# Input-projection columns paired by channel block, with the convolution's taps behind each pair

**Profiler page.** One profiled execution on the slowest core, in us unless ns is written; L12 is line 12 of the kernel. 1 busy time (PEld: TensorE's weight loads), 2 busy tenths in 40 slices (PEclk: granted clock), 3 DMA queues, 4 the chain that ended last, 5 costly groups with the idle time before them and its releaser, 6 DMA issues.

```text
span 1310.8 us, 15792 instructions
## 1 busy us (share of the span) xinstructions
PE 1282.5 (98%) x6218; PEld 1083.0 (83%) x6219; DVE 1002.6 (76%) x1054; ACT 805.0 (61%) x822; POOL 154.5 (12%) x173
## 2 busy tenths in 40 slices
PE   7999999999999999999999999999999999999996
PEld 7997888888888997887788888888888888888885
DVE  5997533333336798789988889889888888888895
ACT  6583433322234575568777777777777777777772
POOL 1581200000001474310000000000000000000120
PEclk9999999999999999999999999999999999999998
DMA  9335796334242125599999999999999999999991
GB/s 306 116 115 185 293 410 211 128 128 128 97 140 76 66 68 203 177 404 389 392 396 388 393 396 386 376 392 384 389 370 387 392 364 394 385 369 376 392 388 55
DMA packets 180704, 373.73 MB, mean 285 GB/s; under 512 B 7172, under 2 KB 60868, under 8 KB 180630
## 3 DMA queue, kind: packets, MB, share of 16 engines
q1 hardware_dynamic: 169062, 336.31, 70.5%
q0 software_dynamic: 9344, 34.26, 6.8%
q10 hardware_dynamic: 2224, 2.18, 0.5%
HBM read 345.89 MB, written 26.82 MB: 284 GB/s over the span
## 4 chain that ended last, share of the span: by engine, by line
PE 91%; DVE 4%; DMA 3%; ACT 2%; issue 1%; SPq 0%; ACTq 0%; DVEq 0%
PE ps L356 28%; PE ps L358 28%; PE ps L357 28%; PE ps L1816 2%; DVE w_lo L333 2%; PE ps L1615 1%; DMA raw<-in_moe_w_down 1%; DMA raw<-in_moe_w_gate 1%; ACT w_hi L685 1%; PE ps L1496 1%; PE ps L1566 1%; DMA ext<-in_norm_mix 0%; PE ps L1762 0%; PE ps L1647 0%; PE ps L1523 0%
## 5 line engine op out<-in xcount | busy, mean ns | idle before, releaser
L333 DVE TENSOR_TENSOR w_lo<-raw,w_hi 128x2048 fp32r<-128x2048 f32 x306 | 698.9, 2290 | 129.7 <-ACT w_hi L685 75.4
L685 ACT ACTIVATE w_hi<-raw 128x2048 fp32r<-128x2048 f32 x264 | 505.9, 1918 | 146.1 <-PE ps L358 126.9
L356 PE MATMUL ps<-w_hi,xT_hi 128*128 128x512 f32 x704 | 279.8, 397 | 0.5 <-DVE xT_lo L1127 0.5
L358 PE MATMUL ps<-w_hi,xT_lo 128*128 128x512 f32 x704 | 274.9, 390 | 0.0
L357 PE MATMUL ps<-w_lo,xT_hi 128*128 128x512 f32 x704 | 274.2, 389 | 0.0
L358 PEld LDWEIGHTS ps<-w_hi,xT_lo 128*128 128x128 f32 x704 | 132.1, 188 | 28.7
L356 PEld LDWEIGHTS ps<-w_hi,xT_hi 128*128 128x128 f32 x704 | 132.2, 188 | 26.5 <-DVE xT_lo L1127 0.7
L357 PEld LDWEIGHTS ps<-w_lo,xT_hi 128*128 128x128 f32 x704 | 132.4, 188 | 26.1
L356 PE MATMUL ps<-w_hi,a_hi 128*128 128x512 f32 x360 | 141.5, 393 | 0.0
L358 PE MATMUL ps<-w_hi,a_lo 128*128 128x512 f32 x360 | 140.3, 390 | 0.0
L357 PE MATMUL ps<-w_lo,a_hi 128*128 128x512 f32 x360 | 140.1, 389 | 0.0
(11 more groups left out here) (209 smaller groups left out, 1495.3 us busy)
## 6 DMA issues: line engine op xcount, KB each, us to landing
raw<-in_moe_w_down SPq DMA_DIRECT2D x88, 1024.0 KB, 8.2
raw<-in_moe_w_gate SPq DMA_DIRECT2D x80, 1024.0 KB, 8.2
raw<-in_moe_w_up SPq DMA_DIRECT2D x80, 1024.0 KB, 8.2
x_rows<-ext POOLq DMA_DIRECT2D x6, 2048.0 KB, 25.4
raw<-in_w_in SPq DMA_DIRECT2D x11, 1024.0 KB, 7.6
raw<-in_dense_w_gate SPq DMA_DIRECT2D x11, 1024.0 KB, 5.5
raw<-in_dense_w_up SPq DMA_DIRECT2D x11, 1024.0 KB, 5.3
raw<-in_dense_w_down SPq DMA_DIRECT2D x11, 1024.0 KB, 5.8
```

The lines of the kernel that those rows point to most:

```text
L333: dve.tensor_tensor(slot(w_lo, s), slot(raw, s), slot(w_hi, s).bitcast(F32), ALU.subtract)\
L356: pe.matmul(out, lh, rh, start=start, stop=False)
L358: return pe.matmul(out, ll, rh, start=False, stop=stop)
L685: act.activation(slot(w_hi, s), slot(raw, s), ACT.Copy).then_inc(hi_ready[s], 1)
```

**Old kernel.**

- time, median of 3 runs: 1315.68 us (1314.94 to 1316.39)
- profiled execution: span from first to last instruction: 1310.8 us (it has no other time on record)
- TensorE busy: 1282.5 us, 98% of the span
- VectorE, ScalarE, GpSimd busy: 1002.6, 805.0, 154.5 us
- mean granted TensorE clock: 0.997 of full speed
- chain that ended last: TensorE 91%, VectorE 4%, DMA 3%, ScalarE 2%

**Task.**

```python
def mixer_layer(x, conv_hist, pool_hist, pos0, norm_g, w_in, conv_w, conv_b, ln_g, ln_b, pool_w, pool_scale, w_out):
    h = rms_norm(x, norm_g)
    u = jnp.einsum('bld,de->ble', h, w_in)
    a = u[..., :CONV_CH] * jax.nn.sigmoid(u[..., CONV_CH:2 * CONV_CH])
    c, new_conv = conv_group(conv_hist, a, conv_w, conv_b, ln_g, ln_b)   # 31 taps by channel, layer norm, silu
    z, new_pool = pool_group(pool_hist, u[..., 2 * CONV_CH:], pos0, pool_w, pool_scale)
    mix = jnp.einsum('ble,ed->bld', jnp.concatenate([c, z], axis=-1), w_out)
    return x + mix, new_conv, new_pool
...
def trunk(x, conv_hist, pool_hist, pos0, weights):
    for l in range(DEPTH):
        x, nc, npl = mixer_layer(...)
        h = rms_norm(x, norm_ffn[l])
        if l % 2 == 0:
            x = x + swiglu(h, dense_w_gate[j], dense_w_up[j], dense_w_down[j])
        else:
            x = x + moe_swiglu(h, router_w[j], router_b[j], moe_w_gate[j], moe_w_up[j], moe_w_down[j])
    return rms_norm(x, norm_final), jnp.stack(new_conv), jnp.stack(new_pool)
```

**Patch.** The columns of `w_in` are permuted on the host once, ahead of the launch, into the order a0 b0 a1 b1 p0 to p3 a2 b2 a3 b3, so the six tiles are loaded in order. The taps of channel block 0 (sample and prompt together) start when the first pair is gated, those of block 1 follow, and the later blocks go two at a time. The low parts of the last four input tiles move from VectorE to GpSimd. The PSUM places of the taps and of the layer norm change, and the prompt's convolution output goes into the first weight slot of `raw` (`y_prompt`), so that the queue of loads waits for the third low part of the convolution (`c_lo`) before it goes on; ScalarE copies the prompt's first two blocks out ahead of the sample's. The diagonal products no longer wait for `conv_a_done`, and the idle products before and after `turn_back(0)` are gone.

```diff
@@ -43,10 +43,9 @@
 NPRM = C_CW + LAYERS * TAPS * NCB
 
 
-WIN_TILES = [0, 2, 4, 5, 1, 3]
 WIN_SLOT = [[0, 1, 2, 3, 4, 5], [0, 1, 2, 3, 5, 4]]
 WIN_BANK = [0, 1, 6, 7] * 3
-A_BLK, B_BLK, P_BLK = [0, 1, 8, 9], [2, 3, 10, 11], [4, 5, 6, 7]
+A_BLK, B_BLK, P_BLK = [0, 2, 8, 10], [1, 3, 9, 11], [4, 5, 6, 7]
 WOUT_TILES = [2, 3, 0, 1]
 WOUT_SLOT = [0, 1, 4, 5]
 
@@ -59,8 +58,7 @@
 TB_ORDER = [2, 0, 1]
 OUT_BANK = [2, 4, 0]
 Y_BANK = [6, 4, 0]
-LN_BANK = [3, 2, 3]
-LN_ROWS = 1024
+LN_BANK = [5, 3, 2]
 LOGIT_ORDER = [0, 1, 2]
 LOGIT_BANK = [0, 6, 7]
 PLACE = [TB_ORDER.index(tb) for tb in range(NTB)]
...
@@ -159,6 +156,7 @@
         stage_p = [place("stage_p0", CH, offset=s0 + 3584), place("stage_p1", CH, offset=s0)]
         stage_c = place("stage_c", 4 * CH, offset=at["raw"] + 2 * TILE * 4)
 
+        y_prompt = place("y_prompt", NCB * SEQ, offset=at["raw"])
         prm_rows = place("prm_rows", 3 * P, offset=at["w_lo"] + 5 * TILE * 4)
 
         diag = [place("diag2", 32 * P, offset=at["w_hi"] + 2 * TILE * 4),
@@ -240,20 +238,25 @@
         def streams(ap):
             return ap.rearrange("p (s t) -> p s t", t=DSEQ)
 
+        def sample_psum(c):
+            return ps[:, 3 if c < 2 else 5, (c % 2) * P:(c % 2 + 1) * P]
+
+        def prompt_psum(c):
+            return (ps[:, 3, SEQ:2 * SEQ], ps[:, 4, 0:SEQ], ps[:, 2, 0:SEQ], ps[:, 2, SEQ:2 * SEQ])[c]
...
@@ -575,7 +578,7 @@
                     sp.dma_start(gbc, GAINS[0].to_broadcast([P, D])).then_inc(S["gain_loaded"], 16)
             for l in range(LAYERS):
                 w = a["w_in"][l].rearrange("(k p) n -> p k n", p=P)
-                for s, t in zip(WIN_SLOT[l], WIN_TILES):
+                for t, s in enumerate(WIN_SLOT[l]):
                     if l == 0 and s == 0:
                         for m in range(2):
                             sp.dma_start(block_of(raw, 0, m), w[:, :, t * 256 + m * P:t * 256 + (m + 1) * P])\
@@ -598,6 +601,7 @@
                 else:
                     for kind in ("g0", "g1"):
                         sp_expert_tile(sp, MAIN[0], 0, kind)
+                sp.wait_ge(S["c_lo"], NTB * (l + 1))
                 if l == 0:
                     sp_dense(sp, dense)
 
@@ -747,25 +751,25 @@
                     act.wait_ge(S["prm_turned"], 1)
                     act.activation(prm[:, :], ps[:, 6, 0:NPRM], ACT.Copy).then_inc(S["prm_ready"], 1)
                     act.wait_ge(S["prm_ready"], 1)
-                for s in WIN_SLOT[l][2:4]:
-                    make_hi(act, s, GEN_WIN[l][s])
                 for c in range(NCB):
                     act.wait_ge(S["hist_turned"], NCB * l + c + 1)
                     act.activation(c_sample(c, 0, CHIST), ps[:, 2 + c, 0:240].rearrange("p (s t) -> p s t", t=CHIST),
                                    ACT.Copy).then_inc(S["hist_ready"], 1)
                     act.activation(p_sample(c, 0, PHIST), ps[:, 2 + c, 240:360].rearrange("p (s t) -> p s t", t=PHIST),
                                    ACT.Copy).then_inc(S["hist_ready"], 1)
+                make_hi(act, WIN_SLOT[l][2], GEN_WIN[l][WIN_SLOT[l][2]])
+
                 def sigmoid(c):
                     act.wait_ge(S["blk_done"], 12 * l + B_BLK[c] + 1)
                     if 4 * l + c:
                         act.wait_ge(S["gated"], 4 * l + c)
                     act.activation(sgm[:, :], ps[:, WIN_BANK[B_BLK[c]], 0:TOK], ACT.Sigmoid)\
                        .then_inc(S["sig_done"], 1)
-
+                sigmoid(0)
+                make_hi(act, WIN_SLOT[l][3], GEN_WIN[l][WIN_SLOT[l][3]])
+                sigmoid(1)
                 make_hi(act, WIN_SLOT[l][4], GEN_WIN[l][WIN_SLOT[l][4]])
-                sigmoid(0)
                 make_hi(act, WIN_SLOT[l][5], GEN_WIN[l][WIN_SLOT[l][5]])
-                sigmoid(1)
 
                 def copy_state(i):
                     act.wait_ge(S["st_turned"], NST * l + i + 1)
@@ -835,10 +839,15 @@
                 make_hi(act, WOUT_SLOT[2], GEN_WOUT[l][2])
                 make_hi(act, WOUT_SLOT[3], GEN_WOUT[l][3])
 
+                def prompt_y(c):
+                    return act.activation(y_prompt[:, c * SEQ:(c + 1) * SEQ], prompt_psum(c), ACT.Identity, bias=bias(c))
                 act.wait_ge(S["conv_a_done"], l + 1)
+                act.wait_ge(lo_ready[WOUT_SLOT[0]], GEN_WOUT[l][0] + 1)
+                prompt_y(0)
+                prompt_y(1)
                 act.wait_ge(S["pe_conv_done"], 2 * l + 2)
                 for c in range(NCB):
-                    ins = act.activation(y_sb(0, c), ps[:, 3, c * P:(c + 1) * P], ACT.Identity, bias=bias(c))
+                    ins = act.activation(y_sb(0, c), sample_psum(c), ACT.Identity, bias=bias(c))
                 ins.then_inc(S["y_ready"], 1)
                 for g in range(NCB):
                     act.wait_ge(S["z_done"], 4 * l + g + 1)
@@ -852,17 +861,8 @@
                         act_ffn_tile(act, dense, "gu"[i], 0)
                     else:
                         expert_hi(act, MAIN[0], i)
-                act.wait_ge(S["y_blk"], NTB * l + 1)
-                act.activation(ext[:, LN_ROWS:LN_ROWS + SEQ], ps[:, 4, 0:SEQ], ACT.Identity, bias=bias(0))
-
-                def prompt_y(c):
-                    o = LN_ROWS + c * SEQ
-                    src = ps[:, 5, 0:SEQ] if c == 3 else ps[:, 2, (c - 1) * SEQ:c * SEQ]
-                    return act.activation(ext[:, o:o + SEQ], src, ACT.Identity, bias=bias(c))
-                act.wait_ge(S["conv_step"], CONV_STEPS * l + PAIR_STEPS)
-                prompt_y(1)
+                act.wait_ge(S["conv_step"], CONV_STEPS * (l + 1))
                 prompt_y(2)
-                act.wait_ge(S["conv_step"], CONV_STEPS * (l + 1))
                 prompt_y(3).then_inc(S["y_ready"], 1)
                 act_square(act, n + 1, 0)
                 normalize(1)
...
@@ -1215,29 +1214,26 @@
                     dve_hT(n, 2, (0,))
                     dve_hT(n, 1, (1,))
                     dve_hT(n, 2, (1,))
-                for s in WIN_SLOT[l][2:5]:
-                    make_lo(dve, s, GEN_WIN[l][s])
                 gated(l, 0)
+                dve.wait_ge(S["gated"], 4 * l + 1)
+                dve.wait_ge(S["hist_ready"], 2 * NCB * (l + 1))
+                conv(l, (0, True, 0, 10), (0, False, 0, 10))
                 gated(l, 1)
-
                 dve.wait_ge(S["gated"], 4 * l + 2)
-                dve.wait_ge(S["hist_ready"], 2 * NCB * (l + 1))
-                conv(l, (0, True, 0, TAPS), (1, True, 0, TAPS), (0, False, 0, TAPS))
+                conv(l, (0, True, 10, TAPS), (0, False, 10, TAPS))
+                conv(l, (1, True, 0, TAPS), (1, False, 0, TAPS))
                 dve.wait_ge(S["conv_step"], steps[0])
                 dve.sem_inc(S["conv_a_done"], 1)
-
-                dve.wait_ge(S["st_copied"], NST * l + 2)
-                conv(l, (1, False, 0, 3))
                 gated(l, 2)
                 dve.wait_ge(S["gated"], 4 * l + 3)
-                conv(l, (1, False, 3, 7), (2, False, 0, 4))
+                dve.wait_ge(S["st_copied"], NST * l + 2)
+                conv(l, (2, False, 0, 4))
                 gated(l, 3)
                 dve.wait_ge(S["gated"], 4 * l + 4)
-                dve.wait_ge(S["st_copied"], NST * l + NPST)
-                three = lambda t, n: conv(l, (1, False, 7 + t, 7 + t + n), (2, False, 4 + t, 4 + t + n), (3, False, t, t + n))
-                three(0, 14)
+                two = lambda t, n: conv(l, (2, False, 4 + t, 4 + t + n), (3, False, t, t + n))
+                two(0, 19)
                 moments(l, 0)
-                three(14, 1)
+                two(19, 2)
                 shift(l, 0)
                 for g in range(NCB):
                     dve.wait_ge(S["z_hi"], 4 * l + g + 1)
@@ -1246,10 +1242,9 @@
                                              scalar=prm[:, C_PS + 4 * l + g:C_PS + 4 * l + g + 1],
                                              in1=a_hi[:, o:o + TOK].bitcast(F32), op0=ALU.mult,
                                              op1=ALU.subtract).then_inc(S["z_lo"], 1)
-                three(15, 3)
+                two(21, 3)
                 c_low(l, 0)
-                three(18, 6)
-                conv(l, (2, False, 28, TAPS), (3, False, 24, 27))
+                two(24, 3)
                 conv(l, (3, False, 27, TAPS))
 
                 def add(i):
@@ -1769,10 +1764,10 @@
                     elif m == 0 or j == 1:
                         pe.wait_ge(lo_ready[s], GEN_WIN[l][s] + 1)
 
-                    if j in (4, 5):
-                        pe.wait_ge(S["gated"], 4 * l + j - 3)
-                    if j in (6, 7):
-                        pe.wait_ge(S["sig_done"], 4 * l + j - 5)
+                    if l == 0 and j == 2:
+                        pe.wait_ge(S["prm_ready"], 1)
+                    if j in (4, 6):
+                        pe.wait_ge(S["gated"], 4 * l + j // 2 - 1)
                     if j >= 8:
                         pe.wait_ge(S["p_done"], 8 * l + 2 * (j - 8) + 2)
                     for k in range(KD):
```

(42 more changed lines are left out.)

**Forecast.** TensorE, busy 98% of the span, was taken to bound the kernel. The terms, with mixers about zero and 4.0 us for the loads' new wait, summed as 1315.7 + 0.2 + 4.0 = 1319.9 us, range 1315.0 to 1323.5.

**After the run.** Slower: a run takes 0.99% more time than it did.

The changed kernel takes 1327.87 us (1323.74 to 1330.07) where the kernel before takes 1315.31 us on the same chip: a ratio of 1.0099, 95% interval 1.0079 to 1.0119, or 12.6 us more. The profiled execution took 1330.07 us, the longest; its span is 1328.2 us against 1310.8 us before, 17.4 us more, so its shares say more than its sum. Chips differ a little in the kernel before (1313.21 to 1315.31 us), so from here on differences between kernels are taken from their ratios to the kernel before on the same chip; 0.1% is 1.3 us.

The account below looks back on a forecast made before the run.

Parts of the forecast that it names:

- The router's products wait about 4 us: Behind the convolution's last low part: late expert tiles make the router's products at 530.62 us wait about 4 us on TensorE.
- The 5 us for ScalarE and VectorE: At the experts' first up-projection tiles, fetched only after the last low part: both in-order engines stand about 5 us.
- The sum: Forecast total for the whole kernel: 1315.7 + 0.2 + 4.0 = 1319.9 us, the 4.0 being TensorE's wait behind the late loads.
- is worth about nothing: Around the sample's transposition back: idle products go (1.19 us for the second set), but the last pooled low part arrives as before.
- About 1.2 us lost per layer: At the diagonal products: TensorE arrives at 70.15 us, the third gating ends near 71 us, about 1.2 us lost per layer.
- About 1.1 us won per layer: At the prompt's transposition: its 1.66 us wait goes as taps end earlier; with the next transposition back, about 1.1 us won.
- Mixers together: about zero: Over both layers' mixers: the loss at the third gating and the gain at the prompt's transposition sum to about zero.
- The way to the faster side: Taps keep up so TensorE never waits for the gating, and late tiles hide behind remaining work: 1311.5 us; faster given 0.12.
- full 3 us: In both mixers: the gain if the taps keep up and TensorE never waits for the gating, part of the 1311.5 us case.
- The dense layer has room: At the dense layer's loads: the same delay as for the experts' tiles was said to fit there.

**Why the prediction had the direction right and the size wrong.**

The forecast was 4.2 us slower, at most 7.8; measured were 12.6. The main cause is the hold of the expert loads: the prompt's convolution output (`y_prompt`) lies in the first weight slot, so the loads wait for the convolution's last low part. With `y_prompt` elsewhere and no hold the changed kernel took 1319.14 us, a ratio of 1.0046 to the kernel before in place of 1.0099, or about 7.0 us less; the kernel before with that hold alone took 1318.70 us against 1313.24 us, a ratio of 1.0050, or 6.6 us more. Each of the two is uncertain by some 3 us. The wait itself lasts 3.50 us; behind it TensorE's clock was granted at 0.50 for about 12 us.

- *The router's products wait about 4 us*: the size was right (3.50 us), the place one step off. TensorE stood ahead of the second block's transposition, because the add of x stood behind the late tile on VectorE. The 5 us for ScalarE and VectorE were right (5.00 and 4.86 us).
- *The sum took that wait at its own length*, 4.0 us. This is the step that failed: the term leaves out the clock behind the wait. The same work after it took 13.62 us in place of 7.80, at clock 0.50. With fourteen idle products in the wait, TensorE was held as long (3.64 us), but the work behind it took 8.22 us at full clock, and the kernel 1321.82 us, 4.1 us less by its ratio of 1.0068, with some 3 us of uncertainty.
- *Removal of the idle products "is worth about nothing"*: true of the waits, and the second step that failed, by the same omission. 4.8 us of products went, and new waits of 4.2 us came in their place. But behind these waits the head of the output projection ran at 0.50, and in the first layer 18.07 us passed up to the prompt's transposition where the kernel before needs 16.6 without its wait. Putting the idle products back took 4.5 us off the changed kernel (1320.68 us, ratio 1.0065; uncertain by 4 us); taking them out of the kernel before cost 1.8 us (1315.64 us, ratio 1.0014).
- *"About 1.2 us lost per layer" to the third gating*: the size was near, 1.49 us by the profile, in part by luck: the gating ended at 73.75 us, not near 71, and TensorE came at 72.5 us, not 70.15. Done after 22 of the 31 tap pairs of block 1, the gating gave 2.5 us (1317.61 to 1315.17 us), in a kernel without the hold, with the idle products and with earlier history loads.
- *"About 1.1 us won per layer"* at the prompt's transposition: right. The 1.66 us ahead of it went, and 0.7 us came ahead of the prompt's transposition back. Most of the 1.8 us ahead of the sample's transposition back comes with the removal of the idle products: taking them out of the kernel before left 1.4 us there.
- *"Mixers together: about zero"*: +0.3 us in waits and idle products. But without the hold the changed kernel was still 6.0 us over the kernel before; its profile shows 3.4 us, by estimate, lost at half clock at the heads of the output projections, and 1.2 us of waiting for the history loads.
- *The way to the faster side*, taps that keep up and late tiles that hide, didn't happen: the waits for the gating and for the late tiles are both in the trace. Its 1311.5 us don't follow from its "full 3 us" either: 1315.7 less 3 is 1312.7, and less 3 for each layer 1309.7. *The dense layer has room*: yes, its first tiles cost TensorE no wait.
- Not foreseen was the 1.52 us wait for the history loads, with half clock behind it in that profile. What it costs stays open: the kernel that keeps these loads as the change has them, with hold, idle products and gating mended, took 1313.50 us, a ratio of 1.0001 to the kernel before, but in its profile the wait is not there.

With the hold, the idle products and the gating mended no loss is left (ratio 1.0001, 0.9992 to 1.0010). Singly, in different kernels, they measured 7.0, 1.8 to 4.5 and 2.5 us, which spans the 12.6. GpSimd's low parts, put alone into the kernel before, changed nothing (ratio 0.9997).

**What to carry to other kernels.**

Price a new wait of the bounding engine with the clock behind it: here 3.5 us of standing cost 7.0 us. When idle products are removed, look at the granted clock of the slices behind them, and not only at the idle time that they covered. A buffer placed over a weight slot makes the loads wait for its last reader, and engines that work in order hand that wait on: here from ScalarE's 5.00 us and VectorE's 4.86 us to TensorE's 3.50 us. Once taps can start early, set how many go ahead of a step that TensorE waits for: 15 pairs in place of 19 ahead of the norm's moments, with half of the output projection ahead of the transposition back, an earlier third gating, and neither hold nor idle products, gave 1306.36 us, 6.7 us under the kernel before; the step from 19 to 15 pairs alone gave 4.5 us.

**What the runs showed of the hardware that was not expected.**

- The clock was granted at 0.50 behind waits of 1.5 to 3.5 us, and not alike in every execution: the kernel before with only the hold added took 1317.66 us at a mean clock of 0.995 and 1325.02 us at 0.991. With the idle products taken out of the kernel before, the same two waits (1.40 and 0.78 us) were followed by 0.50 in the second layer and by 1.00 in the first, in one execution.
- With the history loads issued earlier, a weight tile was split 1.75 us later (21.37 against 19.62 us), and the kernel took 1.6 us longer in one pair of kernels (1315.17 against 1313.50 us), by intervals that overlap. In another pair, with 15 tap pairs first, the order was not settled (ratio 0.9949 early, 0.9959 late).
- GpSimd's subtracts beside VectorE's taps slowed nothing that the time shows (1312.92 against 1313.50 us for the kernel before).
